# Bank pair of the first down unit, and the lead of the normed activation, in a two-layer hybrid encoder

### What does this kernel compute?

```python
def swiglu(h, w_gu, w_down):
    g, u = jnp.split(h @ w_gu, 2, axis=-1)
    return (jax.nn.silu(g) * u) @ w_down
...
        h = modulate(rmsnorm(x, norm2_g[i]), sh2, sc2)
        x = x + g2[:, None, :] * swiglu(h, ffn_w_gu[i], ffn_w_down[i])
    return rmsnorm(x, final_g)
```

### What was edited?

The rule for the bank pair of a unit gives pair 0 to the first unit of the gate/up and cq phases as before; the first down unit of a group now takes the pair that follows that of the last up unit (pair 1 in the groups of 8, after pair 0). The last down unit of such a group then has pair 2. The third group of a layer has a rule of its own, which stays. Each block of k of the normed activation has 64 instead of 16 elements in front of it (256 bytes instead of 64), so that a block's stride is 3328 instead of 3136 bytes. The two small tiles fold and gates_lo now share their 512 bytes.

```diff
-        LEAD = 16
+        LEAD = 64
         H = region(2 * KD * (ROW + 4 * LEAD))
         hs_hi = at("hs_hi", H, [P, KD, LEAD + T], F32R)
         hs_lo = at("hs_lo", H + KD * (ROW + 4 * LEAD), [P, KD, LEAD + T], F32R)
...
-        fold = own("fold", [P, P])
+        FOLD = region(P * 4)
+        fold = at("fold", FOLD, [P, P])
...
-        gates_lo = own("gates_lo", [P, KD, 4, C_HEADS])
+        gates_lo = at("gates_lo", FOLD, [P, KD, 4, C_HEADS])
...
             pairs = 3 if base in ("gu", "down", "cq") else 2
-            u.pair = (0 if u.n == 0 and pairs == 3 else features) % pairs
+            u.pair = (0 if u.n == 0 and base in ("gu", "cq") else features) % pairs
             if base == "down" and u.name.endswith(str(FG - 1)):
                 u.pair = (u.n + 1) % 3
```

### What does the profiler show before the change?

How to read it: one execution, slowest core, us unless ns; L and a number is a source line. 1 busy time by engine, 2 the same in 40 slices (tenths; PEclk the granted TensorE clock), 3 DMA queues, 4 the chain that set the end, 5 groups by cost and what they waited for, 6 DMA issues and landing times.

```text
span 2071.5 us, 28629 instructions
## 1 busy us (share of the span) xinstructions
PE 1970.2 (95%) x11849; PEld 1703.4 (82%) x11849; DVE 1073.7 (52%) x2062; ACT 626.9 (30%) x1157; POOL 77.5 (4%) x127
## 2 busy tenths in 40 slices
PE   5979999987999999999999999988999999999998
PEld 3878888666888888888888888887888888888887
DVE  5785336765797877852256354554552222222233
ACT  5154225643322112211235333433332212211223
POOL 2110000000011110100000000000000000000000
PEclk8989999999999999999999999999999999999999
DMA  9442102012254444432223110121122222222212
GB/s 350 146 128 73 42 21 92 21 31 82 72 152 143 143 142 133 143 92 62 60 63 124 41 42 21 41 102 47 56 62 61 62 63 68 64 61 61 62 56 77
DMA packets 210250, 174.14 MB, mean 84 GB/s; under 512 B 10321, under 2 KB 196793, under 8 KB 208585
## 3 DMA queue, kind: packets, MB, share of 16 engines
q1 hardware_dynamic: 197536, 117.67, 18.9%
q0 software_dynamic: 12288, 48.35, 7.1%
q10 hardware_dynamic: 296, 6.29, 0.8%
HBM read 162.85 MB, written 9.44 MB: 83 GB/s over the span
## 4 chain that ended last, share of the span: by engine, by line
PE 81%; DVE 9%; ACT 4%; issue 3%; DMA 2%; SPq 1%; ACTq 0%; DVEq 0%; POOLq 0%
PE bank L905 60%; PE bank L871 9%; PE bank L1211 2%; DVE early_acc L1809 1%; PE bank L923 1%; DVE w_lo L1782 1%; PE bank L941 1%; DMA early_raw<-in_w_mod_dram 1%; DVE hs_lo L1954 1%; DVE normed L1947 1%; SPq L654 1%; PE bank L1133 1%; PE bank L1156 1%; ACT w_hi L1336 1%; PE bank L1081 1%
## 5 line engine op out<-in xcount | busy, mean ns | idle before, releaser
L905 PE MATMUL bank<-hs_hi,w_hi 128*128 128x256 f32 x1600 | 414.6, 341 | 7.6 <-DVE hs_lo L1954 5.8
L905 PE MATMUL bank<-hs_hi,w_lo 128*128 128x256 f32 x1600 | 413.5, 340 | 0.0
L905 PE MATMUL bank<-hs_lo,w_hi 128*128 128x256 f32 x1600 | 411.1, 338 | 0.0
L1782 DVE TENSOR_TENSOR w_lo<-raw,w_hi 128x1024 fp32r<-128x1024 f32 (+3 forms) x194 | 238.1, 1232 | 239.7 <-ACT w_hi L1336 239.5
L905 PEld LDWEIGHTS bank<-hs_hi,w_hi 128*128 128x128 f32 x1600 | 299.2, 189 | 47.6 <-DVE hs_lo L1954 8.0
L905 PEld LDWEIGHTS bank<-hs_lo,w_hi 128*128 128x128 f32 x1600 | 302.6, 189 | 34.5
L905 PEld LDWEIGHTS bank<-hs_hi,w_lo 128*128 128x128 f32 x1600 | 301.4, 188 | 34.9
L1336 ACT ACTIVATE w_hi<-raw 128x1024 fp32r<-128x1024 f32 (+3 forms) x194 | 205.1, 1061 | 220.9 <-DMA raw<-in_ffn_w_down_dram 127.0
L871 PE MATMUL bank<-w_hi,hs_hi 128*128 128x256 f32 x672 | 212.3, 316 | 8.6 <-ACT z_bv L1389 8.2
L871 PE MATMUL bank<-w_lo,hs_hi 128*128 128x256 f32 x672 | 193.6, 288 | 0.0
L871 PE MATMUL bank<-w_hi,hs_lo 128*128 128x256 f32 x672 | 193.5, 288 | 0.0
(11 more groups left out here) (326 smaller groups left out, 2362.0 us busy)
## 6 DMA issues: line engine op xcount, KB each, us to landing
raw<-in_ffn_w_gu_dram SPq DMA_DIRECT2D x176, 256.0 KB, 3.3
late_raw<-in_w_mod_dram POOLq DMA_DIRECT2D x56, 512.0 KB, 4.4
raw<-in_ffn_w_down_dram SPq DMA_DIRECT2D x64, 256.0 KB, 3.2
early_raw<-in_w_mod_dram POOLq DMA_DIRECT2D x24, 512.0 KB, 4.3
wide<-in_w_mod_dram SPq DMA_DIRECT2D x8, 1024.0 KB, 15.1
raw<-in_odd_w_in_dram SPq DMA_DIRECT2D x16, 512.0 KB, 4.6
raw<-in_even_w_in_dram SPq DMA_DIRECT2D x24, 256.0 KB, 4.8
x_kept<-x ACTq DMA_DIRECT2D x2, 3072.0 KB, 10.8
```

What stands on the lines that cost most here:

```text
L905: last = mm(pair(u.pair)[s], wk[a], seq(operand(o, k), s), start=(k == 0 and n == 0), stop=(k == u.ks - 1 and n == 2))
L1782: v.tensor_tensor(lo, r, hi.bitcast(F32), ALU.subtract).then_inc(unit_split, 1)
```

### What were the times without the change?

| | |
|---|---|
| time, median of 3 runs (lowest to highest) | 2072.83 us (2071.67 to 2073.7) |
| profiled execution: its own time, span | 2073.22 us, 2071.5 us |
| granted TensorE clock, mean | 0.979 |
| TensorE matmul busy | 1970.2 us (95%) |
| VectorE busy | 1073.7 us (52%) |
| ScalarE busy | 626.9 us (30%) |
| chain that ended last | TensorE 81%, VectorE 9%, ScalarE 4%, issue 3%, DMA 2% |
| line 905 (feature units), share of that chain | 60% |

### Faster or slower?

The edit saved 0.81% of the run time.

The changed kernel took 2057.53 us (median of 6 runs, 2049.83 to 2065.32), the kernel before 2073.26 us beside it (6 runs, 2070.07 to 2080.64): a ratio of 0.9919, with a 95% interval of 0.9890 to 0.9949. The profiled execution took 2063.27 us, its span is 2061.5 us, the mean granted clock 0.979 as before. TensorE is busy for 1968.2 us, VectorE for 1073.8 us, ScalarE for 627.6 us. So it is faster, as forecast, but by 15.7 us, twice the forecast. Its runs lie further apart, and in two groups: three from 2049.83 to 2052.75 us, three from 2062.31 to 2065.32 us. The median lies between them, where no run does; the profiled execution is of the upper group.

A forecast was written before the change was run, and what follows sets the result against it. The prediction took TensorE to bound the kernel in both feed-forward blocks. Waits of 6.5 us and 1.4 us of clock summed to a 7.9 us gain, likeliest time 2064.9 us, range 2062.0 to 2069.0 us.

The forecast's parts named there:

- The bank pair: First down units of each layer's two large groups: four waits for VectorE, 6.5 us together, go with the next pair.
- The clock behind the long stop: After the 3.04 us stop before a first down unit: the halved clock goes too, some 1.4 us gained.
- The lead: Matmuls on the normed activation: the wider lead changes only where blocks start, counted as nothing (395 ns against 396 ns).
- The rival for slower: Longer stride makes 4800 feature matmuls on the normed activation 3 ns slower each, 14.4 us, to 2079 us; chance of slower 0.04.

### Why was the prediction wrong, and where it was right?

The forecast was a gain of 7.9 us by the bank pair and nothing by the lead; 15.7 us were measured. The outcome has two causes of about the same size, and the lead is the one that the forecast lacked. With the bank pair alone the kernel took 2062.09 us for 2072.79 us (ratio 0.9951), with the lead alone 2065.61 us (0.9956). The product of the two ratios, 0.9907, lies within the interval measured for both together (0.9919, 0.9890 to 0.9949).

**The bank pair: right.** The prediction said that the first down unit waits for VectorE to read the last up unit's banks, four times, 6.5 us in all, and that the next pair takes this off the path. After the change these waits are 0.0 us, and the matmuls start before VectorE's reads, not behind them. The prediction gave 7.9 us with the clock; the starts of the same matmuls give 8.4 us with the bank pair alone. That kernel's 2062.09 us lies within the range that was forecast for the whole change, though by its medians it gained 10.7 us, and the 2.3 us beyond the four places are not explained.

**The clock behind the long stop: right.** After the stop of 3.04 us the granted clock had been 0.50 (1.2 GHz of 2.4) for 2.6 us; after a stop of 1.16 us it stayed at 1.00. With the stop gone, 17 matmuls start in 2.6 us at a granted clock of 1.00, for 8. The Trainium skill, in "TensorE: Matmul & The Clock Gate", Part 1, says that "the default state is throttled, and activity releases the throttle"; the trace agrees, by these 8 and 17 matmuls. At this place the bank pair alone saved 4.6 us: 3.04 us of waiting and some 1.6 us behind it, where 1.4 us had been forecast.

**The lead: wrong, and this is the step that failed.** The prediction counted nothing for it, since matmuls on the normed activation took 395 ns on average and those on the hidden tiles, which have no lead, 396 ns. Two things were wrong in that. The durations of matmuls that overlap aren't their pace; the steps from start to start are. And the mean over the hidden tiles mixed two speeds, which the stretches of the kernel before show: 290 matmuls in 50 us in one down phase of layer 1, 285 in another, with TensorE fully busy at the full clock in both. A pair of matmuls (256 and 512 columns, one product) repeats every 346.7 ns (the quick pattern) or every 353.3 ns (the slow one) there, and every 351.5 ns on the normed activation. With the lead of 64 elements, which lets every block start at a multiple of 256 bytes from the tile's start, the normed activation has those two paces too. Its 2400 pairs in the feature units gain up to 2400 x 4.8 ns = 11.5 us in the quick pattern and lose 2400 x 1.8 ns = 4.3 us in the slow one; the lead alone measured a ratio of 0.9956, 9 us of 2072.79.

**The rival for slower** was that the longer stride makes these matmuls slower. The lead alone made the kernel faster, so that didn't happen here, though the neighbourhood was rightly suspected: with the same stride and every block starting 64 bytes lower, the pairs on the normed activation take 353.3 ns and the kernel takes 2068.37 us, 6 us more than with the bank pair alone and the old lead, 4.3 us of it by the pace.

**The spread.** The runs of the whole change fall into two groups, 2049.83 to 2052.75 us and 2062.31 to 2065.32 us, at about the same mean granted clock (0.979 to 0.981 and 0.978 to 0.980). The profiled execution, 2063.27 us, is of the upper group: quick in the feed-forward block of layer 0, slow in that of layer 1, which took 524.7 us for 524.6 us before, although its two waits were gone. With the lead alone and the quick pattern the same block took 517.6 us, with some 2.3 us of waits still in it. From these numbers an estimate: with layer 1 quick as well, the whole change takes 2063.27 - 7.1 - 2.3, about 2054 us, near the lower group. That the pattern of a layer parts the two groups is an inference; no run of the lower group was profiled. So it is luck that the upper group lies within the forecast range: in the profiled execution a pace that was not forecast shortened the block of layer 0 (528.6 us for 540.3 between the starts of the same two matmuls) and ate up the gain by the bank pair in layer 1. Nor does every spread come from the patterns. With every block starting 64 bytes lower only the 1056 pairs on hidden tiles have two paces, a difference of 1056 x 6.6 ns = 7.0 us, but ten runs lie 13.0 us apart and follow the mean granted clock, from 2063.74 us at 0.981 to 2076.72 us at 0.976. The kernel before has the same 1056 pairs, and its 18 runs lie 9.0 us apart.

**What stays open.** What decides which pattern a stretch falls into is found in part. In the feed-forward blocks of the six traces the pattern changes only behind an interruption, which is an idle TensorE or two small matmuls (128x32) between the pairs, or where the operand passes to blocks that start differently. Twenty times the down units follow the gate and up units without idle time where the blocks of the normed activation do not all start at a multiple of 256 bytes from the tile's start (leads of 16 and 48, and the starts 64 bytes lower), and each time they begin in the slow pattern. With both parts of the change all ten such passages, from gate and up to down units and back, keep the pattern they had, and so each layer has one pattern to its end. Behind idle time either pattern came, and why is open: in front of layer 1's gate units TensorE idles for 0.82 and 1.18 us with both parts and goes on in the slow pattern, for 0.83 and 1.17 us with the lead alone and goes on in the quick one. Nor was it found what collides: that the place where the blocks of the moving operand start, relative to 256 bytes, counts for the pace, and that the same starts in another order (a lead of 48 for 16) give 349.6 for 351.5 ns, is shown; where in the reading of the operands the time goes is not. The Trainium skill, in "SBUF — State Buffer", Operand start alignment, says of its measurements that they are "about legality, not speed", and gives no price; here a shift of 64 bytes at the same stride was the difference between 2057.53 and 2068.37 us, medians of runs that both spread by over 12 us.

### What carries over to other kernels?

Where matmuls follow each other without waits, take their pace from start to start, stretch by stretch, and not from mean durations: two phases with the same work and a full clock can differ by 2%, and a mean over them hides it. When the stride of a matmul's operand has been padded, try a padding that lets every block start at the same place relative to 256 bytes as the unpadded tiles do, as the lead of 64 elements did here, and look at the spread of several runs and not at a median alone: it can lie between two groups. A unit that takes the PSUM bank of the unit just in front of it waits for the reader; with a third pair to hand the order of the pairs at the seams between phases is worth a look.

### What did the runs show of the hardware that was not expected?

- At a granted clock of 1.00, the pace of the matmul pairs (256 and 512 columns, three products of high and low parts) depended on where the blocks of the moving operand start, relative to 256 bytes counted from the tile's start: 346.7 or 353.3 ns at one equal start, 353.3 ns with every start 64 bytes lower (one trace), 351.5 or 349.6 ns when the start moves on by 64 or by 192 bytes from block to block.
- With equal starts at a multiple of 256 bytes there are two patterns, at a granted clock of 1.00 in both, and the matmuls keep the one they fell into for tens to over a hundred microseconds, until something interrupts them: two matmuls of 128x32 between the pairs turned 353.3 into 346.7 ns twice in the kernel with the bank pair alone.
